# Key and value projections in 104 page steps in place of 112, and the new tokens' sequences in every second step

## The chip, the cores and the metric

The kernel runs on one core of one Trainium2 chip. The metric is the device time of one launch in microseconds (us); lower is better. Three runs of the kernel before took 3085.87, 3099.41 and 3099.41 us, so the median is 3099.41 us.

## What is computed

One inference step of a two-layer decoder. Layer 0 mixes tokens by differential attention with ALiBi, layer 1 by causal pooling; both are followed by a SwiGLU feed-forward. The part that matters here is layer 0:

```python
q, k, v = diff_qkv(up, w_qkv[a])              # prompt: 16 meta + 256 tokens
...
qs, kn, vn = diff_qkv(us, w_qkv[a])           # samples: 8 sequences of 8 new tokens
k_past = cache_k[a, page_table].reshape(b_s, past_len, N_HEADS, 2, HEAD_DIM)
v_past = cache_v[a, page_table].reshape(b_s, past_len, N_HEADS, V_DIM)
o_s = diff_attend(qs, pos_new, ((k_past, v_past, pos_past), (kn, vn, pos_new)), lam, slopes)
```

The prompt attends to itself, head by head. Each sample sequence attends to 16 cached pages of 128 keys and values (1 MB of keys and 1 MB of values a page, gathered by a page table) and to its own new tokens. A head has two sub-heads of 128 features, whose softmaxes are combined as softmax1 - lambda * softmax2. All arithmetic is float32; the projections split each operand into a high and a low part and take three matmuls for one product.

## The kernel before

The program is written out by hand for each engine. TensorE (PE) is kept at work nearly all the time: query projections, then a **page stage** of 128 page steps (8 sequences x 16 pages, `for t in range(PAGES)`, L2116 on PE), then the output projection, the feed-forward of layer 0, layer 1 and its feed-forward. The change touches the page stage alone.

A page step t on PE does, in this order:

- `turn_keys(t, 0)` and `turn_keys(t, 1)` (L1946): 16 transposes of page t's keys into two PSUM banks, ps0 and ps1, four at a time. ScalarE (ACT, `keys_out` L963) copies ps0 and VectorE (DVE, `keys_out` L1410) copies ps1 to the tile keyT. A bank can be filled again only once it is copied.
- `turn_probs` (L1982), one transpose of the probabilities of an earlier page (t - 5).
- `scores(t)` (L1962): 32 small matmuls of the queries with keyT, once the last of the four copies has landed.
- `values(t - 6)` (L1993): 16 small matmuls with the cached values.

Between these stands other work:

- **Projections.** 16 blocks (8 heads, first keys then values) of 16 chunks each; a chunk is 6 matmuls of `project` (L1906). `KV_QUOTA` (L77) says how many chunks a step takes: seven steps a block, so 14 steps a head and 112 in all. The first chunk of a step stands between the two halves of `turn_keys`, the others behind `turn_probs`. In the step behind a block's last chunk (`KV_END`), `turn_block` (L1926) stands in that gap instead: DVE first scales the block (`kv_features`, L1341), PE turns it, and ACT and DVE copy the turned rows out (`kv_rows`, L1352 on DVE); only then may the next block's first chunk start. The weights come in 512 KB loads through a ring of three buffers, are split by ACT (L947) and by GpSimd (POOL, L782).
- **Prompt tiles.** Three tiles a head, spread over the 13 steps after the head's blocks are done: `tile_at` (L596) places tile n at KV_STEPS * (head + 1) + 1 + 4 * (n % 3), with scores at phase 0, biases on DVE at phase 1 (L1510), softmax, turn and values at phase 2 (`tile_join` L1527 on DVE), mean squares at phase 3, and at phase 4 the norm on DVE (`tile_normed`, L1545) and the turn back on PE (`tile_back`, L2108).
- **New tokens.** `NEW_AT` (L99) gives a sequence its step. In step t PE computes `new_scores` behind `values` (L2009, at the step's end), DVE adds the bias and finds the maximum. In step t + 1 ACT takes exponents, PE turns them (`turn_new_probs`, ahead of `scores`) and multiplies by the new values at the end (`new_values`, L2031). In step t + 2 DVE adds the result (`new_values`, L1471). All eight need the last block's keys and values.
- **Joining pairs** of sequences at steps 122, 124, 126, and features of the residual turned back at 124 to 127.

DVE's order within a step is fixed too: kv_features, the copy of the second bank's first half, `new_queries` (L1402), kv_rows, `add_values` (L1443, only where t % 4 is 2), new_values, tile biases or tile_join, tile_normed, then the copy of the second bank's second half, for which `scores` waits.

The SyncE (SP) queue issues the page loads in halves of 512 KB through a ring of 10 buffers. Four more become free once the projections are done (`MORE_FROM`, L136, at KV_STEPS * 8 + 3). POOL issues some other loads and the stores of the new keys and values.

Of the kernel before, what the change touches and what calls it, by code (L numbers as in the profile page):

```python
# [19 lines left out]
NB, NT = 8, 8  # L20
# [52 lines left out]

KV_BLOCKS = 2 * H
KV_RAW, KV_HI = 3, 2
KV_STEPS = 14
KV_QUOTA = (2, 2, 3, 2, 2, 3, 2)  # L77


def projections():  # L80


    chunks, ends = {}, {}
    for block in range(KV_BLOCKS):
        t, c = len(KV_QUOTA) * block, 0
        for n, count in enumerate(KV_QUOTA):
            chunks[t + n] = [(block, c + i) for i in range(count)]
            c += count
        ends[t + len(KV_QUOTA)] = block
    return chunks, ends  # L90


KV_AT, KV_END = projections()
KV_FIRST = {4 * block + c // 4: t for t, work in reversed(KV_AT.items()) for block, c in reversed(work)}
KV_LAST = {4 * block + c // 4: t for t, work in KV_AT.items() for block, c in work}


NEW_SEQ = (7, 0, 1, 2, 3, 4, 5, 6)
NEW_AT = {113 + n: n for n in range(NB)}  # L99
PAIR_AT = {122 + 2 * p: p for p in range(3)}  # L100
HX_AT = {124 + c: c for c in range(4)}
HX_BANKS = (4, 4, 4, 4) + 4 * (6, 7, 4)
# [32 lines left out]
PAGE_LOAD = {what: n for n, what in enumerate(IN_STEPS)}  # L135
MORE_FROM = PAGE_LOAD["k", KV_STEPS * H + 3, 0]  # L136
LESS_FROM = PAGE_LOAD["k", PAGES - 3, 0]
# [121 lines left out]
def trunk(nc, x_prompt, x_sample, cache_k, cache_v, state_pool, page_table, meta_tokens, mix_norm, ffn_norm,  # L259
# [5 lines left out]
    with ctx:  # L265
# [330 lines left out]
        def tile_at(t, phase):  # L596

            for n in range(TILES):
                if KV_STEPS * (n // 3 + 1) + PA0 + PHASES * (n % 3) + phase == t:
                    return n  # L600
            return None
# [262 lines left out]
        def _(act):  # L864
# [98 lines left out]
            def keys_out(t, g):  # L963

                act.wait_ge(kt_full, 4 * t + g + 1)
                if t:
                    act.wait_ge(s_full, t)
                act.activation(keyT[:, 512 * g:512 * g + 512], ps[g % 2][:, :], ACT.Copy)\  # L968
                    .then_inc(kt_act, 1)
# [20 lines left out]
            def new_exps(n):  # L990

                g = 4 * NB + n
                act.wait_ge(nmax, n + 1)
                act.activation(sc_new[n % 2][:, :], sc_new[n % 2][:, :], ACT.Exp, bias=neg_max(g),
                               accum_out=part_sum(g)).then_inc(nexp, 1)
                act.activation(shrink(g), neg_max(state_ahead(g)), ACT.Exp, bias=neg_max(g), scale=-1.0)\
                    .then_inc(nexp, 1)

            def new_probs_out(n):

                act.wait_ge(nt_full, n + 1)
                act.wait_ge(n_clear, 1)
                if n:
                    act.wait_ge(nv_done, n)
                src = ps[4][0:ROWS[2], P:2 * P].rearrange("p (m a x) -> p a m x", a=2, x=2 * NT)
                act.activation(aT_of(aT_new)[0:ROWS[2]], src, ACT.Copy).then_inc(nt_out, 1)
# [45 lines left out]
            def tile_features(n):  # L1052

                h, qt, r, _, _ = tile_of(n)
                act.wait_ge(pa_back, n + 1)
                act.activation(qT[:, 2 * h:2 * h + 2, P * qt:P * qt + r],
                               ps[6][:, 0:2 * P].rearrange("p (f x) -> p f x", f=2)[:, :, 0:r], ACT.Copy)\
                    .then_inc(pa_done, 1)
# [3 lines left out]
            for t in range(PAGES):  # L1062
                keys_out(t, 0)
                if t - 1 in NEW_AT:
                    new_exps(NEW_AT[t - 1])
                if t in KV_END:
# [8 lines left out]
                if tile_at(t, 4) is not None:  # L1075
                    tile_features(tile_at(t, 4))
                if t - 1 in NEW_AT:
                    new_probs_out(NEW_AT[t - 1])
                for n in range(2, 4 * KV_BLOCKS):
# [126 lines left out]
        def _(dve):  # L1206
# [195 lines left out]
            def new_queries(n):  # L1402

                if n > 1:
                    dve.wait_ge(n_full, n)
                for odd in range(2):
                    dve.tensor_scalar(qp_of(qp_new, odd), query_rows(NEW_SEQ[n], odd), 1.0, None, ALU.mult)\
                        .then_inc(qn_set, 1)

            def keys_out(t, g):  # L1410

                dve.wait_ge(kt_full, 4 * t + g + 1)
                if t:
                    dve.wait_ge(s_full, t)
                dve.tensor_scalar(keyT[:, 512 * g:512 * g + 512], ps[g % 2][:, :], 1.0, None, ALU.mult)\  # L1415
                    .then_inc(kt_dve, 1)
# [139 lines left out]
            for t in range(PAGES):  # L1556
# [4 lines left out]
                keys_out(t, 1)  # L1561
                if NEW_AT.get(t, 0):
                    new_queries(NEW_AT[t])
                if t in KV_END:
# [745 lines left out]
```

## Time and profile before

| | us |
|---|---|
| median of 3 runs | 3099.41 (3085.87 to 3099.41) |
| the profiled execution, its own time | 3087.13 |
| its span | 3085.3 |
| of it, PE busy | 3044.2 (99%) |
| DVE, ACT, POOL busy | 1498.7, 1062.0, 292.1 |
| granted TensorE clock | 0.998 |

The profile is of one execution, 1.83 us shorter in span than in time. Its page gives the whole; the page stage lies between 142 and 977 us. There the views of use are the timeline of one engine (each row a group of equal instructions with its start and length, and in brackets the idle time before it and who ended it), the waits, and the table of windows, which gives busy times, granted clock, the busy share of the 16 DMA engines and what they moved in GB/s.

### The profile page before, as it was taken

The page shows a single profiled execution, that of the slowest core. Times are in us where ns is not written, and L with a number is a line of the kernel's source. Part 1 is how long each engine was busy: PE and PEld are TensorE (multiplying, and loading weights), DVE is VectorE, ACT ScalarE, POOL GpSimd, SP SyncE. Part 2 cuts the span into 40 slices and gives each one's busy share as a digit, 9 for nine tenths or more (in the row PEclk, how much of TensorE's full clock was granted, in tenths as well). Part 3 has the DMA queues.
Part 4 walks back from the last instruction along what each step waited for, and adds up shares of the span by engine and source line. Part 5 has one row for each costly group of instructions (what it writes and reads, how often), then busy time and mean ns, then how long its engine had stood idle before and what let it go on. Part 6 is the DMA issues. An engine that isn't in the chain of part 4 may idle for free.

```text
span 3085.3 us, 60346 instructions
## 1 busy us (share of the span) xinstructions
PE 3044.2 (99%) x25478; PEld 2908.3 (94%) x25478; DVE 1498.7 (49%) x2166; ACT 1062.0 (34%) x1503; POOL 292.1 (9%) x233
## 2 busy tenths in 40 slices
PE   9999999999989999999999999999999999999998
PEld 9988888888867999999999999998999999999998
DVE  4434444444456554444444444456444544445445
ACT  4234443434434332323223222335332333333333
POOL 0032222222200210000000000023000000000002
PEclk9999999999999999999999999999999999999999
DMA  6499999999999454444444444443444444444442
GB/s 211 153 368 376 373 379 375 383 372 374 374 363 309 149 168 141 146 138 141 145 150 137 139 149 142 145 137 99 155 139 156 144 151 150 151 151 150 151 151 89
DMA packets 378809, 638.06 MB, mean 207 GB/s; under 512 B 15624, under 2 KB 261871, under 8 KB 377999
## 3 DMA queue, kind: packets, MB, share of 16 engines
q1 hardware_dynamic: 373984, 620.68, 57.9%
q0 software_dynamic: 3328, 11.24, 1.1%
q8 instruction: 204, 3.34, 0.5%
q10 hardware_dynamic: 1230, 2.29, 0.2%
q14 instruction: 63, 0.52, 0.0%
HBM read 625.37 MB, written 9.23 MB: 206 GB/s over the span
## 4 chain that ended last, share of the span: by engine, by line
PE 94%; DVE 3%; ACT 2%; issue 1%; POOL 0%; ACTq 0%; DVEq 0%; POOLq 0%
PE ps L1824 74%; PE ps L1953 7%; PE ps L1977 4%; PE ps L2002 4%; DVE halves L1217 1%; ACT halves L881 1%; PE ps L2104 1%; PE ps L2084 1%; PE ps L2260 1%; PE ps L1991 0%; PE ps L1934 0%; PE ps L1783 0%; DVE hid L1684 0%; PE ps L2038 0%; DVE hid L1679 0%
## 5 line engine op out<-in xcount | busy, mean ns | idle before, releaser
L1217 DVE TENSOR_TENSOR halves<-raw,halves 128x2048 fp32r<-128x2048 f32 x300 | 687.6, 2292 | 662.2 <-ACT halves L881 662.1
L881 ACT ACTIVATE halves<-raw 128x2048 fp32r<-128x2048 f32 x300 | 573.4, 1911 | 853.3 <-PE ps L1824 848.5
L1824 PE MATMUL ps<-yhi,halves 128*128 128x336 f32 x2816 | 650.1, 315 | 0.2 <-DVE halves L1217 0.2
L1824 PE MATMUL ps<-x1hi,halves 128*128 128x320 f32 x2816 | 620.0, 308 | 1.8 <-DVE halves L1217 1.8
L1824 PEld LDWEIGHTS ps<-yhi,halves 128*128 128x128 f32 x2816 | 482.5, 189 | 0.6 <-issue 0.5
L1824 PEld LDWEIGHTS ps<-x1hi,halves 128*128 128x128 f32 x2816 | 471.9, 188 | 2.5 <-issue 2.0
L1824 PE MATMUL ps<-ylo,halves 128*128 128x336 f32 x1408 | 445.3, 316 | 0.0
L1824 PE MATMUL ps<-x1lo,halves 128*128 128x320 f32 x1408 | 434.2, 308 | 0.0
L1824 PE MATMUL ps<-hid_wide,halves 128*128 128x336 f32 x2112 | 328.7, 316 | 0.2
L1824 PEld LDWEIGHTS ps<-hid_wide,halves 128*128 128x128 f32 x2112 | 324.1, 189 | 2.9 <-issue 2.9
L1824 PE MATMUL ps<-hid_dense,halves 128*128 128x320 f32 x2112 | 313.3, 309 | 2.9 <-DVE hT L1708 2.9
L1824 PEld LDWEIGHTS ps<-hid_dense,halves 128*128 128x128 f32 x2112 | 309.2, 188 | 5.4 <-DVE halves L1217 5.4
L968 ACT ACTIVATE keyT<-ps 128x512 f32<-128x512 f32 x256 | 153.0, 598 | 456.6 <-PE ps L1953 456.6
L1415 DVE TENSOR_SCALAR keyT<-ps 128x512 f32<-128x512 f32 x256 | 176.7, 690 | 212.8 <-PE ps L1953 212.6
L1824 PEld LDWEIGHTS ps<-ylo,halves 128*128 128x128 f32 x1408 | 266.3, 189 | 0.1
L1824 PEld LDWEIGHTS ps<-x1lo,halves 128*128 128x128 f32 x1408 | 264.1, 188 | 0.1
L1824 PE MATMUL ps<-xhi,halves 128*128 128x336 f32 x1020 | 235.9, 316 | 1.6 <-DVE halves L1217 1.3
L1953 PEld LDWEIGHTS ps<-ident,raw 128*128 128x128 f32 x1600 | 179.0, 141 | 41.0 <-issue 37.7
L817 POOL TENSOR_SCALAR ug<-hT,gains 128x336 f32<-128x336 f32 (+1 forms) x32 | 40.8, 1286 | 1862.1 <-DVE hT L1708 1862.1
L1708 DVE TENSOR_TENSOR hT<-hT,ps 128x336 f32<-128x336 f32 (+1 forms) x352 | 162.7, 492 | 109.9 <-PE ps L1824 109.7
L1953 PE MATMUL ps<-ident,raw 128*128 128x128 f32 x1600 | 212.7, 276 | 3.1 <-ACT keyT L968 3.1
L782 POOL TENSOR_TENSOR kv_lo<-kv_raw,kv_hi 128x1024 fp32r<-128x1024 f32 x62 | 146.8, 2368 | 605.6 <-ACT kv_hi L947 605.6
(238 smaller groups left out, 3225.1 us busy)
## 6 DMA issues: line engine op xcount, KB each, us to landing
raw<-in_w_gate_up_dram SPq DMA_DIRECT2D x176, 1024.0 KB, 5.1
raw<-in_cache_k_dram SPq DMA_DIRECT2D x200, 512.0 KB, 7.0
raw<-in_cache_v_dram SPq DMA_DIRECT2D x194, 512.0 KB, 7.4
raw<-in_w_down_dram SPq DMA_DIRECT2D x88, 1024.0 KB, 5.0
kv_raw<-in_w_qkv_dram SPq DMA_DIRECT2D x64, 512.0 KB, 7.8
page<-in_cache_v_dram SPq DMA_DIRECT2D x62, 512.0 KB, 7.8
page<-in_cache_k_dram SPq DMA_DIRECT2D x56, 512.0 KB, 7.4
raw<-in_w_qkv_dram SPq DMA_DIRECT2D x16, 1024.0 KB, 5.8
```

What stands on the lines that cost most here:

```text
L782: pool.tensor_tensor(kv_lo[n % KV_RAW][:, :], kv_raw[n % KV_RAW][:, :], kv_hi[n % KV_HI][:, :].bitcast(F32), ALU.subtract).then_inc(kv_spl ...
L817: pool.tensor_scalar(ug[:, c, c0:T], hT[:, c, c0:T], gain_of(k, c), None, ALU.mult).then_inc(norm_f, 1)
L881: act.activation(whi[t][:, :], raw[r][:, :], ACT.Copy).then_inc(hi_ready[t], 1)
L968: act.activation(keyT[:, 512 * g:512 * g + 512], ps[g % 2][:, :], ACT.Copy)\
L1217: dve.tensor_tensor(wlo[t][:, :], raw[r][:, :], whi[t][:, :].bitcast(F32), ALU.subtract)\
L1415: dve.tensor_scalar(keyT[:, 512 * g:512 * g + 512], ps[g % 2][:, :], 1.0, None, ALU.mult)\
L1708: dve.tensor_tensor(h, h, ps[4 + e][:, 0:w], ALU.add).then_inc(bank_free[4 + e], 1)
L1824: mm = pe.matmul(out, l, r, start=first and n == 0, stop=last and n == 2)
L1953: mm = pe.transpose(ps[g % 2][:, P * e:P * e + P], src[:, P * c:P * c + P], ident)
L1977: mm = pe.matmul(ps[2][32 * b:32 * b + 32, 0:PAGE], q_strip(i, a, b), keyT[:, P * j:P * j + P], start=(a == 0), stop=(a == 3), skip_group_ ...
L2002: mm = pe.matmul(ps[3][32 * b:32 * b + 32, 0:VD], aT_strip(aT[v % 4], h), src[:, VD * b:VD * b + VD], start=(v % GROUP == 0 and a == 0), s ...
L2084: mm = pe.matmul(ps[6 + j][0:r, 0:ke], qT[:, 2 * h + j, P * qt:P * qt + r], kTh[h % 2][:, j, 0:ke], start=True, stop=True)
```

## The change

```diff
-KV_STEPS = 14
-KV_QUOTA = (2, 2, 3, 2, 2, 3, 2)
+KV_STEPS = 13
+KV_QUOTAS = ((2, 3, 2, 3, 2, 2, 2), (3, 2, 3, 3, 2, 3))
 def projections():
     chunks, ends = {}, {}
+    t = 0
     for block in range(KV_BLOCKS):
-        t, c = len(KV_QUOTA) * block, 0
-        for n, count in enumerate(KV_QUOTA):
-            chunks[t + n] = [(block, c + i) for i in range(count)]
-            c += count
-        ends[t + len(KV_QUOTA)] = block
+        c = 0
+        for count in KV_QUOTAS[block % 2]:
+            chunks[t] = [(block, c + i) for i in range(count)]
+            t, c = t + 1, c + count
+        ends[t] = block
     return chunks, ends
-NEW_AT = {113 + n: n for n in range(NB)}
+NEW_AT = {106 + 2 * n: n for n in range(NB)}
```

A key block takes seven steps still, a value block six. So a head takes 13 steps, and the last 24 of the 128 steps have no projections where 16 had none. The prompt tiles follow by `KV_STEPS`, the weight loads and splits by the quotas, and the four extra page buffers come with page 107 in place of 115. New scores stand in steps 106, 108, ..., 120 in place of 113 to 120. In the changed file all lines behind L83 are one further down. Two places show what moves.

DVE, before: a tile's norm (L1549) in one step, and in the next the scaled value block (L1350) with its turned rows (L1362, L1364), around step 28.

```order
L1415 TENSOR_SCALAR keyT<-ps 128x512
L1549 SCALAR_TENSOR_TENSOR pa_o<-ps,pa_n,subln 128x256
L1415 TENSOR_SCALAR keyT<-ps 128x512
L1425 SCALAR_TENSOR_TENSOR sc_126<-cst,ps 128x128
L1431 TENSOR_REDUCE run<-sc_126 128x1
L1433 SCALAR_TENSOR_TENSOR run<-run 128x1
L1350 TENSOR_TENSOR vTh<-ps,r_80 128x336 x2
L1415 TENSOR_SCALAR keyT<-ps 128x512
L1362 TENSOR_SCALAR v_tm_116<-ps 128x2x128
L1364 TENSOR_SCALAR v_new<-ps 80x128
L1415 TENSOR_SCALAR keyT<-ps 128x512
```

DVE, the change, step 26: the value block and the norm of a tile's third part (now L1550).

```order
L1351 TENSOR_TENSOR vTh<-ps,r_80 128x336 x2
L1416 TENSOR_SCALAR keyT<-ps 128x512
L1363 TENSOR_SCALAR v_tm_116<-ps 128x2x128
L1365 TENSOR_SCALAR v_new<-ps 80x128
L1448 SCALAR_TENSOR_TENSOR o_all<-o_all,run,ps 128x256
L1550 SCALAR_TENSOR_TENSOR pa_o<-ps,pa_n,subln 128x256
L1416 TENSOR_SCALAR keyT<-ps 128x512
```

The norm now stands in the same step as the block's end, behind its rows.

PE, before: step 120, one of eight that take both the turn and values of one sequence (L2029, L2038) and the scores of the next (L2022).

```order
L1953 MATMUL ps<-ident,raw_51 128x128 x16
L1991 MATMUL ps<-ident,sc_127 128x128
L2029 MATMUL ps<-ident,sc_new_130 80x128
L1977 MATMUL ps<-keyT,qp_last 32x128 x16
L2002 MATMUL ps<-raw_52,aT_122 32x256 x8
L2038 MATMUL ps<-v_new,aT_new 32x256 x8
L2022 MATMUL ps<-k_new,qp_new 32x80 x16
```

PE, the change: steps 116 and 117 of the same stretch.

```order
L1954 MATMUL ps<-ident,raw_51 128x128 x16
L1992 MATMUL ps<-ident,sc_126 128x128
L1978 MATMUL ps<-keyT,qp_last 32x128 x16
L2003 MATMUL ps<-raw_52,aT_122 32x256 x8
L2023 MATMUL ps<-k_new,qp_new 32x80 x16
L1954 MATMUL ps<-ident,raw_53 128x128 x16
L1992 MATMUL ps<-ident,sc_127 128x128
L2030 MATMUL ps<-ident,sc_new_131 80x128
L2114 MATMUL ps<-ident,pa_o 128x128 x2
L1978 MATMUL ps<-keyT,qp_last 32x128 x16
L2003 MATMUL ps<-page_110,aT_123 32x256 x8
L2039 MATMUL ps<-v_new,aT_new 32x256 x8
```

What one step did is now in two, and neither has a projection in it.

## Rows read from the trace of the kernel before

**Rows 1.** Windows: length, busy us and count by engine, clock, DMA share, GB/s

```profile
142.20:863.10 720.90, 719.88 (x9059) 618.87 (x9056) 322.82 (x751) 287.92 (x693) 189.84 (x136) 1.00 1.00 370
863.10:935.10 72.00, 60.93 (x1084) 47.45 (x1080) 39.93 (x128) 27.18 (x92) 5.51 (x10) 1.00 1.01 359
870.00:880.00 10.00, 8.15 (x153) 6.72 (x155) 6.12 (x18) 3.74 (x11) 0.00 (x0) 1.00 1.02 322
890.00:900.00 10.00, 8.71 (x136) 6.52 (x135) 4.79 (x18) 4.71 (x17) 1.63 (x3) 1.00 1.04 412
```

**Rows 2.** PE's timeline (start us, length us): where steps 8, 9, 10 start

```profile
185.08 1.09 PE L1953 MATMUL ps<-ident,raw 128*128 128x128 f32 x8
...
190.80 1.09 PE L1953 MATMUL ps<-ident,raw 128*128 128x128 f32 x8
...
197.44 0.33 PE L1953 MATMUL ps<-ident,page 128*128 128x128 f32 x1
```

**Rows 3.** PE's timeline: steps 113 to 124 start, and inside step 116

```profile
869.02 1.09 PE L1953 MATMUL ps<-ident,raw 128*128 128x128 f32 x8
...
874.91 1.09 PE L1953 MATMUL ps<-ident,raw 128*128 128x128 f32 x8
...
882.12 1.09 PE L1953 MATMUL ps<-ident,page 128*128 128x128 f32 x8
...
890.97 1.09 PE L1953 MATMUL ps<-ident,page 128*128 128x128 f32 x8
892.40 1.10 PE L1953 MATMUL ps<-ident,page 128*128 128x128 f32 x8 [0.34 <-ACT keyT L968]
...
894.33 1.08 PE L1977 MATMUL ps<-keyT,qp_last 128*32 128x128 f32 x32 [0.61 <-DVE keyT L1415]
...
896.06 1.08 PE L2038 MATMUL ps<-v_new,aT_new 80*32 80x256 f32 x16
896.93 0.77 PE L2022 MATMUL ps<-k_new,qp_new 128*32 128x80 f32 x32
897.63 0.55 PE L1953 MATMUL ps<-ident,raw 128*128 128x128 f32 x3
...
905.41 1.09 PE L1953 MATMUL ps<-ident,raw 128*128 128x128 f32 x8
...
913.00 1.10 PE L1953 MATMUL ps<-ident,page 128*128 128x128 f32 x8
...
921.49 1.04 PE L1953 MATMUL ps<-ident,raw 128*128 128x128 f32 x8
...
928.09 1.09 PE L1953 MATMUL ps<-ident,raw 128*128 128x128 f32 x8
...
935.05 1.09 PE L1953 MATMUL ps<-ident,page 128*128 128x128 f32 x8
...
940.74 1.09 PE L1953 MATMUL ps<-ident,page 128*128 128x128 f32 x8
...
946.97 0.27 PE L1953 MATMUL ps<-ident,raw 128*128 128x128 f32 x1
```

**Rows 4.** DVE's timeline: a tile's biases and the key copy, step 118

```profile
908.13 0.87 DVE L1515 SCALAR_TENSOR_TENSOR pa_s<-cst,ps 128x256 f32<-128x256 f32 x2
908.91 0.69 DVE L1415 TENSOR_SCALAR keyT<-ps 128x512 f32<-128x512 f32 x1
```

**Rows 5.** DVE's timeline: a value block's last row copy, step 42, and a tile's norm

```profile
406.84 0.28 DVE L1364 TENSOR_SCALAR v_new<-ps 80x128 f32<-80x128 f32 x1
407.04 0.47 DVE L1447 SCALAR_TENSOR_TENSOR o_all<-o_all,run,ps 128x256 f32<-128x256 f32 x1
...
899.96 0.47 DVE L1549 SCALAR_TENSOR_TENSOR pa_o<-ps,pa_n,subln 16x256 f32<-16x256 f32 x1
```

**Rows 6.** PE's timeline: the first chunk behind `turn_probs` in step 42

```profile
407.22 0.39 PE L1824 MATMUL ps<-xhi,kv_hi 128*128 128x336 f32 x1
```

**Rows 7.** Waits, the stage's end: who waited for whom, us in total, times, longest

```profile
PEld ps L2002 <- DMA raw<-in_cache_v_dram: 0.5, 1, 0.5
```

## The prediction
> **What bounds the kernel now.** I read the table of windows first, then PE's timeline step by step, then DVE's for the steps that are longer than their work, and last the waits on loads.
>
> The windows say that the page stage is two stages. From 142.2 to 863.1 us, the 112 steps with projections, PE is busy for 719.88 of 720.90 us [rows 1]. In the ten steps behind them, 863.1 to 935.1, it is busy for 60.93 of 72.00 us, so it idles 15% of the time; the granted clock is 1.00 in both, the full 2.4 GHz [rows 1]. So a projecting step costs what PE issues, and a step without projections costs its work and a wait.
>
> How large each is, PE's timeline tells. Step 8 (two chunks) lasts 190.80 - 185.08 = 5.72 us, step 9 (three chunks) 197.44 - 190.80 = 6.64 us [rows 2]. A chunk is thus 0.92 us, and a step stripped of its chunks would be 5.72 - 2 x 0.92 = 3.88 us of pure PE work. Now step 116, which has no chunk and no tile work on PE, but a turn, new values and new scores: it lasts 897.63 - 890.97 = 6.66 us. Its last two parts are 896.93 - 896.06 = 0.87 us (new values) and 897.63 - 896.93 = 0.70 us (new scores) [rows 3]. Without them it is 6.66 - 0.87 - 0.70 = 5.09 us. The turn of the new probabilities lies inside a wait and costs nothing. So a **bare step** costs 5.09 us where its work is 3.88: 1.21 us of waiting. The two bracketed waits show where: 1.43 us pass from the first group of transposes to the second, which waits for ACT's copy of the first bank, and the scores wait for DVE's last copy [rows 3]. In a projecting step a chunk stands in each of these places and hides both.
>
> **The change, part by part.**
>
> *Eight more bare steps.* All 256 chunks, 16 turned blocks and 24 tiles are still computed, so the chunks' 0.92 us are neither saved nor added. But steps 104 to 111 lose their cover: eight steps go from 3.88 to 5.09 us. That is 8 x 1.21 = **+9.7 us**. Bounds: half of it, 4.9 us, if other work were to hide one of the two waits; 9.7 if none does. The order says that new scores and values stand behind the scores, so they hide neither, and I take 9.7.
>
> *Collisions in the tail.* I call a collision what a bare step costs beyond 5.09, plus 0.70 if it has new scores and 0.87 if it has new values. From the starts [rows 3], with 863.1 for the start of step 112 [rows 1]: step 112 0.8 (the last block's turn), 113 0.1, 114 0.55, 115 2.2, 116 0, 117 1.1, 118 0.9, 119 1.8, 120 0, 121 1.0; together 8.5. They come from a tile part or from a DVE that is still at something else when the last key copy is due. In step 118 that copy starts only at 908.91, 3.50 us into the step, behind the biases of 0.87 us [rows 3, 4]. After the change a sequence's queries and new values fall on even steps for DVE and its turn on odd ones. Same tile parts, new places: 104 gets 112's 0.8 and 0.2 for the tile turned back there; 105 is as 113 (0.1); 107 and 111 are as 115 and 119 less 0.6 each, since DVE has no new queries and values ahead of the softmax there (1.6 and 1.2); 109 and 113 as 117 and 121 less a little (0.9 and 0.9); the even steps 106, 110, 114 have biases together with t % 4 = 2, as 118 (0.4, 0.9, 0.8); 115 and 118 keep 0.6 and 0.2. Together 8.6. So spreading the sequences gains in the odd steps what the biases cost in the even ones: **+0.1 us**. Bounds: -8.5 (all collisions gone) to +4 (each of the four odd tile steps as dear as before, and the even ones added).
>
> *Steps 122 to 127* lose the last tile. Step 122 lasts 5.69 us and step 123 6.23 us [rows 3], 0.60 and 1.14 above a bare one. The tile's biases and its softmax, turn and values are most of that: **-1.6 us**, between 0 and -1.7.
>
> *A new meeting.* In the 14-step pattern a head's last tile is normed and turned back in the step before a value block ends; with 13 it falls into that very step. On DVE the norm then stands behind the block's scale and rows. In step 42 the last row copy starts at 406.84 and DVE is free at about 407.04; the norm takes 0.47 us, so it would end at 407.51, where PE reaches the place at 407.22 [rows 5, 6]. PE waits 0.3 to 0.35 us with the next block's first chunk and the scores queued behind it. Where t % 4 is 2 the running sum of values (407.04 in step 42) goes first and the wait is 0.75. Six such steps have projections: 26, 39, 52, 65, 78, 91; of them 26 and 78 have t % 4 = 2. 4 x 0.35 + 2 x 0.75 = **+2.9 us**. No row shows the meeting itself: at least 0 (PE may hide it), at most 6 x 0.75 = 4.5. It can't gain, since it removes no wait.
>
> *At no cost:* denser chunks. Weight groups are still split two steps or more after their load is issued, as before, and PE's busy share of 719.88 in 720.90 us shows that no split was late [rows 1]. On SP each weight load still stands behind the page loads of the step in which its buffer comes free, so no page waits longer for its turn. Fewer pages a head make the loads lighter: 13 steps of pages in place of 14 for the same projections. If that cover were gone, each late group would stall PE at its first chunk.
>
> Sum: 9.7 + 0.1 - 1.6 + 2.9 = **+11.1 us**. Against the profiled execution, 3087.13 us, that is 3098.2. That execution is 12.3 us below the median of the runs shown, whose two levels are 3085.87 and 3099.41; against the median it is 3110.5. No row tells on which level the changed kernel's median will lie, so I take the middle, **3104.4 us**, and hold to the difference of 0.36%. A measurement of this kernel can tell about 0.5% from no change.
>
> **The rivals.**
>
> *The loads bind the tail (slower).* A bare step eats four half pages, 2.097 MB. At the tail's mean step after the change (18 steps of 5.09, eight times 1.57 and 8.6 give 112.8 us, or 6.27 a step) that asks for 335 GB/s. The DMA engines are busy all the time in both stages (share 1.00 and 1.01) and the rate was 322 GB/s in one 10 us window and 412 in another [rows 1]. If 322 held through the last 24 steps, each would cost 6.5 us, 156.3 in all, where the sum has 112.8 and some 36.4 behind it, 149.2: 7.1 us more, so +18.2, 3105.3 on the profile's level or 3117.6 on the median's, slower by 0.59%. It decides below 335 GB/s. For it: the stage's only wait on a load, 0.5 us, is at its very end, so loads have little to spare there [rows 7]. Against: 322 fell where POOL loads the prompt's rows, while 412 held two steps later.
> The Trainium skill (DMA: Bandwidth & Descriptors, Specifications) gives about 358 GB/s as the HBM limit of one core; by that rule no step could be under 5.86 us, the steps from 122 on would grow, and the sum would be about +14. Trace and rule differ here, since 370 GB/s held for 720.9 us and 412 for 10 [rows 1], so I don't take the rule for a bound.
>
> *The spread pays (no change).* If the sequences in every second step end all collisions, the sum is 9.7 - 8.5 - 1.6 + 0 = -0.4 us, 3086.7. For it: in step 116, with queries and new values but no tile part, DVE is not late. Against: in the change the biases still meet queries and new values in steps 110 and 114. Even this does not reach 0.5% (15.5 us), for all collisions together are 8.5.
>
> **How the numbers follow.** Forecast 0.67, loads 0.20, spread 0.13. Of the forecast 0.10 goes to slower, as 11.1 us and some 4 us of error can pass 15.5; of the loads 0.18; together 0.28. Faster needs runs that fall on different levels: 0.04, from the spread. No change: 0.68. The range: from 3091, which is the lower level with +5, to 3118, which is the loads' case on the median. Within the forecast alone it is 3093 to 3115.
>
> **What would show it.** In the changed kernel's timeline, steps 104 and behind without tile parts should last 5.8 us (new scores) and 5.95 (new values), and steps 0 to 103 should shrink by some 31 us less 3 against the 112 before. DVE's tile norm should start behind the row copies in steps 26, 39, and so on, with PE waiting 0.3 to 0.8 us for it; there were no waits for the norm of that size among projecting steps before. I am wrong if the waits list PE or weight loads behind a page load by more than 2 us, if bare steps are much shorter than 5.8, or if PE waits for a split of projection weights.

## The result, and the profile after

The changed kernel takes 3102.02 us (median of 16 runs, 3099.30 to 3110.89) where the kernel before took 3095.01 us on the same chip (16 runs, 3085.70 to 3112.06). The ratio is 1.0031, 95% interval 1.0018 to 1.0044: a little slower, within the 0.5% that the prediction called no change. It had forecast 3104.4 us and +0.36%. The profiled executions lie further apart: 3102.15 us now, 3087.13 before. Why the medians differ by 7 us and the profiles by 15 is what most of the experiments are about.

The page's first part for the changed kernel, and its windows over steps 0 to 103 (projections), steps 104 to 121, and three pieces of step 114 (us, busy us and count by engine in the order PE, PEld, DVE, ACT, POOL, then clock, DMA share, GB/s):

```profile
span 3100.3 us, 60346 instructions
PE 3047.6 (98%) x25478; PEld 2908.0 (94%) x25478; DVE 1494.4 (48%) x2166; ACT 1064.4 (34%) x1503; POOL 292.3 (9%) x233
```

```profile
142.09:834.37 692.28, 689.74 (x8537) 593.97 (x8536) 301.95 (x718) 276.33 (x662) 189.96 (x136) 1.00 0.98 361
834.37:951.84 117.47, 97.84 (x1607) 75.49 (x1608) 58.82 (x171) 43.00 (x131) 6.08 (x11) 0.99 0.99 363
900.00:902.00 2.00, 1.34 (x11) 0.95 (x9) 1.82 (x6) 1.19 (x3) 0.00 (x0) 1.00 1.01 373
902.00:904.00 2.00, 0.93 (x20) 0.96 (x24) 1.46 (x5) 0.47 (x3) 0.00 (x0) 0.80 1.02 408
904.00:906.00 2.00, 2.00 (x33) 1.53 (x29) 0.35 (x1) 0.41 (x3) 0.00 (x0) 0.50 1.03 412
```

Against [rows 1], the projecting steps shrank from 720.90 us (112 steps) to 692.28 us (104 steps), by 28.6 us; the stretch behind them up to step 122 grew from 72.00 us (10 steps) to 117.47 us (18 steps), by 45.5. In that stretch PE is now busy for 97.84 of 117.47 us, so it idles 17%. In step 114 the granted clock is at 0.50 between 904 and 906 us, the lower level of 1.2 GHz; PE had been busy for 2.27 of the 4 us ahead. Nothing of that kind stood in the tail before, at 1.00 throughout [rows 1].

PE's timeline of the changed kernel (start us, length us, in brackets the idle time before): step 116, which has new scores and no tile part, and the new scores of step 120.

```profile
913.88 1.04 PE L1954 MATMUL ps<-ident,raw 128*128 128x128 f32 x8
915.25 1.10 PE L1954 MATMUL ps<-ident,raw 128*128 128x128 f32 x8 [0.34 <-ACT keyT L969]
...
917.18 1.08 PE L1978 MATMUL ps<-keyT,qp_last 128*32 128x128 f32 x32 [0.72 <-DVE keyT L1416]
918.05 1.07 PE L2003 MATMUL ps<-raw,aT 128*32 128x256 f32 x16
918.92 0.77 PE L2023 MATMUL ps<-k_new,qp_new 128*32 128x80 f32 x32
919.61 1.09 PE L1954 MATMUL ps<-ident,raw 128*128 128x128 f32 x8
...
943.08 0.72 PE L2023 MATMUL ps<-k_new,qp_new 128*32 128x80 f32 x27
945.41 0.34 PE L2023 MATMUL ps<-k_new,qp_new 128*32 128x80 f32 x5 [1.61 <-issue]
```

Step 116 lasts 919.61 - 913.88 = 5.73 us, of which new scores 0.7: a bare step of 5.03 us with the two waits of [rows 3], for ACT's copy and for DVE's last one. In step 120 PE stops for 1.61 us in the middle of 32 equal matmuls, and the trace names nothing that it waits for ("issue"). PE's waits from step 104 to the stage's end (us in total, times, longest), as the changed kernel has them:

```profile
PE ps L1978 <- DVE keyT L1416: 10.9, 16, 1.6
PE ps L1954 <- ACT keyT L969: 7.9, 23, 0.3
PE ps L2023 <- issue: 1.6, 1, 1.6
...
PE ps L2003 <- DMA page<-in_cache_v_dram: 0.8, 2, 0.5
```

The waits for key copies are 18.8 us. The kernel before has 10.0 from its step 112 to the stage's end (line numbers one lower), and no gap in the new scores:

```profile
PE ps L1953 <- ACT keyT L968: 5.1, 15, 0.3
PE ps L1977 <- DVE keyT L1415: 4.9, 6, 1.5
```

So eight more bare steps added 8.8 us of them.

The new meeting stands in DVE's timeline of step 39, the norm (L1550) behind both row copies, and PE's turn of the normed tile (L2114) behind it:

```profile
394.96 0.42 DVE L1363 TENSOR_SCALAR v_tm<-ps 128x256 f32<-128x256 f32 x1
395.30 0.28 DVE L1365 TENSOR_SCALAR v_new<-ps 80x128 f32<-80x128 f32 x1
395.50 0.47 DVE L1550 SCALAR_TENSOR_TENSOR pa_o<-ps,pa_n,subln 128x256 f32<-128x256 f32 x1
```

```profile
395.63 0.27 PE L1992 MATMUL ps<-ident,sc 128*128 128x128 f32 x1
396.02 0.44 PE L2114 MATMUL ps<-ident,pa_o 128*128 128x128 f32 x2
```

The Trainium skill's limit of about 358 GB/s for one core (DMA: Bandwidth & Descriptors, Specifications), which the prediction set aside, is passed here again: 412 GB/s from 904 to 906 us, and 363 on the mean of the 117 us.

### The profile page after: what moved, and what is told of

It reads as the page before. It is cut to its first block, busy times and chain, and to the rows that moved or that the text cites. A ratio compares the mean times of both kernels' runs of the same rounds, so it can differ in the third digit from the quotient of the medians.

```text
span 3100.3 us, 60346 instructions
## 1 busy us (share of the span) xinstructions
PE 3047.6 (98%) x25478; PEld 2908.0 (94%) x25478; DVE 1494.4 (48%) x2166; ACT 1064.4 (34%) x1503; POOL 292.3 (9%) x233
## 4 chain that ended last, share of the span: by engine, by line
PE 92%; DVE 3%; ACT 2%; issue 1%; DMA 0%; POOL 0%; ACTq 0%; SPq 0%; DVEq 0%; POOLq 0%
PE ps L1825 74%; PE ps L1954 7%; PE ps L1978 4%; PE ps L2003 3%; DVE halves L1218 1%; ACT halves L882 1%; PE ps L2105 1%; PE ps L2085 1%; PE ps L2261 0%; DVE keyT L1416 0%; PE ps L1992 0%; PE ps L1935 0%; ACT keyT L969 0%; DMA page<-in_cache_v_dram 0%; DVE hid L1685 0%
```

## Experiments

Four groups of questions: the parts of the change (1 to 3), what covering the waits gives (4), what makes runs of one kernel differ (5 to 8), and the change with page traffic halved (9 to 12). "The stage" is counted from the first key transpose to the first matmul of the output projection: 840.7 us in the profile of before, 857.6 in that of after.

**1. The projections alone.**

```
-NEW_AT = {106 + 2 * n: n for n in range(NB)}
+NEW_AT = {113 + n: n for n in range(NB)}
```

> The changed kernel with the new tokens' sequences back in consecutive steps 113 to 120: the shorter key and value projections alone. Theory (eight more steps without projection chunks at 5.09 us in place of 3.88 us of matmul work; the spread of the new tokens is worth nothing): steps 0 to 104 as in the changed kernel (692.3 us), steps 104 to 122 eight bare steps (40.7 us) and then the kernel before's 71.9 us, 112.6 us in place of the changed kernel's 117.5 us where its half-clock stretch and its 1.61 us gap do not come, so 0 to 5 us under the changed kernel and +0.2 to +0.4% over the kernel before. Rival (the spread pays: every second step with new tokens lets the copies catch up): 5 to 12 us over the changed kernel. Rival (page loads bind the tail): the same time as the changed kernel, with TensorE waiting on page loads in steps 104 to 112.

Measured: 3106.05 us (12 runs, 3104.26 to 3112.26), 1.0040 of the kernel before (1.0022 to 1.0057). Steps 0 to 103 take 692.3 us as expected, the rest of the expectation failed: steps 104 to 121 take 122.1 us, not 112.6, and the time is 4.0 us over the changed kernel, between the theory (0 to 5 under) and the first rival (5 to 12 over). PE's waits say why:

```profile
PE ps L1978 <- DVE keyT L1416: 8.9, 15, 1.1
PE ps L1954 <- ACT keyT L969: 7.9, 23, 0.3
PE ps L2023 <- issue: 4.7, 3, 2.8
```

The copies' waits are 16.8 us, two less than in the changed kernel; the gaps inside the new scores (L2023) are three, 4.7 us together, and behind the longest the clock stood at half from about 948 to 955 us. In this profile, with sequences in a row, the gaps are more. Whether the spread is worth something without them was open until experiment 12.

**2. The norm ahead of the row copies.**

```
+early = t in KV_END and tile_at(t, 4) is not None
+if early:
+    tile_normed(tile_at(t, 4))
 if t in KV_END:
     kv_rows(KV_END[t])
...
-if tile_at(t, 4) is not None:
+if tile_at(t, 4) is not None and not early:
     tile_normed(tile_at(t, 4))
```

> The changed kernel with the tile's norm ahead of the row copies on VectorE in the steps that end a value block (26, 39, 52 and so on), so that the norm no longer waits behind them. Theory (the meeting of norm and row copies costs +2.9 us): steps 0 to 104 take 1.5 to 2.9 us less than the changed kernel's 692.3 us, the steps 26, 39, 52 come back to about 6.6 us from 6.9 to 7.5 us; the end comes as much earlier, 0 to 3 us under the changed kernel. Rival (the meeting costs nothing, since the row copies set the step): within 0.5 us in steps 0 to 104, or longer, since the row copies now come 0.4 us later. Rival (page loads set the stage's end): steps 0 to 104 shorter, the stage's end unmoved.

Measured: steps 0 to 103 take 690.08 us, 2.2 less. Steps 26, 39, 52, 65, 78, 91 go from 7.33, 6.93, 7.48, 6.93, 7.33, 6.93 us to 6.72, 6.72, 7.14, 6.72, 6.72, 6.72. All runs: 3100.76 us, 1.0025 (1.0008 to 1.0042), 1.3 us under the changed kernel, which the medians alone would not show. The term was there and was 2.2 us where the prediction had 2.9: 0.61 us in each of steps 26 and 78, where it had 0.75, and 0.21 to 0.34 in the others, where it had 0.35. In step 39 of this run DVE's norm is at 393.66, ahead of the row copies (394.05, 394.38), and PE's turn follows the one ahead of it at once:

```profile
394.38 0.27 PE L1995 MATMUL ps<-ident,sc 128*128 128x128 f32 x1
394.49 0.38 PE L2117 MATMUL ps<-ident,pa_o 128*128 128x128 f32 x2
```

**3. The projections in 96 steps.**

```
-KV_STEPS = 13
-KV_QUOTAS = ((2, 3, 2, 3, 2, 2, 2), (3, 2, 3, 3, 2, 3))
+KV_STEPS = 12
+KV_QUOTAS = ((3, 2, 3, 3, 2, 3), (3, 2, 3, 3, 2, 3))
```

> The projections in 96 steps (quotas 3, 2, 3, 3, 2, 3 in every block) in place of 104: eight more bare steps again, so the suspected cost twice; the tiles' norm no longer falls into the steps that end a value block. Theory (1.21 us of uncovered wait in each bare step): +9.7 us for eight steps, less 2.6 to 2.9 us for the meeting that is gone, so about +7 us (+0.2%) over the changed kernel and +0.5 to +0.7% over the kernel before; no TensorE wait on page loads within steps 96 to 120. Rival (page loads bind the tail, and the last page sets the stage's end): the pages are as many, so the stage ends when it did, 0 to +2 us, with waits of TensorE on loads. Rival (the changed kernel is slower through its half-clock stretch and its 1.61 us gap only): no more than +2 us.

Measured: 3111.74 us (9 runs), 1.0048 (1.0032 to 1.0064), 9.7 us over the changed kernel by the medians; by the profiles the stage takes 864.3 us, 6.7 more, where about 7 were expected. The 857.6 us that this compares with have the half clock of step 114 in them; against experiment 6, the same stage without it (855.8 us), it is 8.5. PE's waits for copies in the tail are 16.1 + 10.6 = 26.7 us, 7.9 more for eight more steps, where the first eight gave 8.8:

```profile
PE ps L1978 <- DVE keyT L1416: 16.1, 24, 1.1
PE ps L1954 <- ACT keyT L969: 10.6, 31, 0.3
```

The cost is steady, about 1 us of wait for each step that loses its chunks. No wait on a page lay within steps 96 to 120; at the stage's end 1.3 us did.

**4. The two waits covered by values.**

```
+LATE = range(105, 124)
...
 turn_keys(t, 0)
...
+late = valued_in(t - 1) if t - 1 in LATE else []
+for v in late:
+    values(v, (0,))
 turn_keys(t, 1)
...
+for v in late:
+    values(v, (1,))
 scores(t)
-for v in valued_in(t):
+for v in valued_in(t) if t not in LATE else []:
     values(v)
```

On DVE, the sums of these values move behind the scores of their step.

> The changed kernel with the values of steps 105 to 123 put into the next step's two waits: four heads between the two halves of the keys' transposes, four ahead of the scores (each 0.54 us of matmuls). Theory (the two waits of a bare step, 1.21 us together, are what it costs): the steps 105 to 121 lose 0.8 to 1.1 us each, 14 to 19 us in all, and the time falls by that up to the point from which page loads bind: the tail's DMA share is 0.82 to 1.03 by windows of 8 us and 0.97 on the mean, so loads can only come some 4 to 6 us sooner, and the fall is 4 to 8 us, with the rest turned into waits on page loads at the stage's end. Rival (page loads bind the tail already): within 2 us of the changed kernel. Rival (the bare steps are held by ACT's and VectorE's chain itself, not by what TensorE does in the waits): the waits only move, within 2 us too, but with no wait on page loads.

Measured: 3101.95 us, 1.0023 (1.0008 to 1.0038), level with the changed kernel. Step 122 starts 9.25 us sooner after step 0, and the stage ends only 1.9 us sooner (855.7). The waits:

```profile
PE ps L2010 <- DMA raw<-in_cache_v_dram: 3.1, 5, 0.7
PE ps L1961 <- DMA page<-in_cache_k_dram: 2.3, 1, 2.3
PE ps L1985 <- DVE keyT L1419: 2.2, 10, 0.5
PE ps L2031 <- issue: 2.1, 1, 2.1
PE ps L1961 <- ACT keyT L972: 1.4, 4, 0.3
PE ps L2010 <- DMA page<-in_cache_v_dram: 1.2, 3, 0.7
...
PE ps L1961 <- DVE keyT L1419: 0.9, 1, 0.9
```

18.8 us of waits for copies became 4.5, 14.3 less, as the theory said, and page loads are waited for 6.6 us in place of 0.8. But only 9.25 us of that reached step 122, with 2.3 us of the page waits and a gap of 2.1 us ahead of it, and 1.9 us the stage's end, where 4 to 8 were expected. Even these 1.9 us are not clear: the profile compared with has the half clock of step 114, and against experiment 6, whose tail is the same without it, step 122 comes 7.6 us sooner and the stage's end 0.1. By the total the first rival has it right, within 2 us of the changed kernel; but pages did not bind already, as they were waited for 0.8 us there. They bind as soon as the copies' waits are gone.

**5 and 6. PE kept busy between the feed-forward phases** (5 in the kernel before, 6 in the changed one). In the profile of the experiment with the norm first, the clock was at half from 2098.2 to 2128.9 us. The rows around its start, and behind them the same place of the kernel before, where it fell for less than 4 us:

```profile
2094.00:2096.00 2.00, 0.53 (x5) 0.27 (x3) 1.56 (x3) 1.26 (x2) 1.74 (x2) 1.00 0.00 0
2096.00:2098.00 2.00, 1.38 (x12) 1.42 (x13) 0.15 (x1) 0.23 (x1) 0.00 (x0) 1.00 0.04 8
2098.00:2100.00 2.00, 2.00 (x12) 2.00 (x11) 0.95 (x2) 0.68 (x2) 0.00 (x0) 0.54 0.00 0
```

```profile
2084.00:2086.00 2.00, 0.84 (x7) 0.87 (x8) 0.52 (x1) 0.05 (x1) 0.28 (x1) 1.00 0.00 0
2086.00:2088.00 2.00, 2.00 (x12) 2.00 (x12) 0.51 (x1) 0.45 (x1) 0.00 (x0) 0.56 0.03 8
...
2090.00:2092.00 2.00, 2.00 (x19) 2.00 (x19) 1.02 (x2) 1.02 (x3) 0.00 (x0) 1.00 0.00 0
```

```
+def hold(n):
+    take("pb", 5, 0)
+    for _ in range(n):
+        pe.matmul(ps[5][:, 0:P], ones[:, :], ones[:, :], start=True, stop=True)
 ffn(0, "f0", U_F0, 0, lambda d: d and rows_out(2, "ut", tiles, banks, range(3 * d - 3, 3 * d)))
+hold(2)
 row_means(2, tiles)
 rows_out(2, "ut", tiles, banks, range(9, 12))
+hold(9)
```

> The kernel before with dummy matmuls of the ones tile (2 before the row means, 9 after the last row transposes) where TensorE waits between the two feed-forward phases, at 2080 to 2086 us. Theory (the runs of one kernel differ by how long the granted clock stays at half after TensorE's waits there: not at all in the changed kernel's profile, 3.4 us in that of before, 29 us in that of the experiment with the norm first, whose time after the stage's end is 13 us longer): the runs come together at 3085 to 3089 us, median 3087 us in place of 3095 us. Rival (half-clock stretches fall anywhere, and the ones seen at this place are chance): median 3093 to 3097 us, spread as before.

> The changed kernel with the same dummy matmuls between the feed-forward phases. Theory (the half clock at that place hides part of the change's price, since it took more from the runs of the kernel before, median 9.8 us over the lowest, than from those of the changed kernel, 2.7 us): median 3098 to 3101 us, 12 to 15 us (0.39 to 0.48%) over the kernel before with the same dummy matmuls, near the sum of my terms (11.1 us) plus what the half clock and the instruction gap take in the tail (3.2 us). Rival (the price is 7 us, the difference of the medians): 5 to 9 us between the two.

Measured: before with it 3093.80 us (12 runs, 3084.38 to 3101.21), 0.9997 (0.9980 to 1.0013) of the kernel before; after with it 3101.22 us (3098.30 to 3104.29), 1.0026 (1.0014 to 1.0039). The half clock at that place is in neither profile any more, and the longest runs are gone, but both theories failed: the median of before did not come down, and the two differ by 7.4 us; both rivals' numbers hold. The profile shows why. The twelve runs of the kernel before with this edit fall into two groups: five at 3084.4 to 3086.4, five at 3093.6 to 3095.7, all with a mean granted clock of 0.999, and two above at 0.997. The profiled one is of the upper group, and its tail differs from [rows 3]: steps 112 to 121 take 81.4 us in place of 71.9, 3.4 us of them at the half clock (from 910.3 us, behind the longest gap). PE's waits and timeline there:

```profile
PE ps L2022 <- issue: 5.7, 5, 2.3
PE ps L1977 <- DVE keyT L1415: 4.5, 6, 1.2
PE ps L1953 <- ACT keyT L968: 4.4, 13, 0.3
```

```profile
906.87 0.46 PE L2022 MATMUL ps<-k_new,qp_new 128*32 128x80 f32 x14
909.65 0.57 PE L2022 MATMUL ps<-k_new,qp_new 128*32 128x80 f32 x18 [2.33 <-issue]
```

The gap runs from 907.33 to 909.65. Among the DMA packets of the trace, a 16 KB instruction load starts at 907.18 and takes 1.07 us; the gap ends 1.4 us after it has landed. (In the changed kernel's step 120 the load lands at 944.01 and the gap ends at 945.41.) The same load starts when PE has issued some 21,950 instructions here and some 21,770 in the profile without gaps. So it reads as PE having run out of instructions. All of the page stage's gaps of over 0.6 us without a releaser ("issue" in the views) bear this out: in the ten profiles with full loads there are eighteen, in nine of the ten (the kernel before has none), and each ended 1.2 to 1.7 us after such a load had landed. The loads took 1.0 to 1.3 us, the median of a whole run being 1.0 to 1.1; what was late was their start. That it was late because page loads fill the DMA engines (share 0.97 to 1.03 in the 4 us ahead of sixteen of the eighteen loads, 0.78 and 0.70 ahead of the last two of this profile) was then a guess, for experiment 9.

**7. Dummy transposes in the tail's waits.**

```
+def fill(n, t, taken):
+    pe.wait_ge(s_out, t)
+    pe.wait_ge(pt_out, taken)
+    for _ in range(n):
+        pe.transpose(ps[2][:, 3 * P:4 * P], ones[:, :], ident)
...
+elif 105 <= t < 124:
+    fill(4, t, t - TURN_LAG)
 turn_keys(t, 1)
...
+if 105 <= t < 122 and all(tile_at(t, p) is None for p in (0, 2, 4)):
+    fill(4, t, t - TURN_LAG + 1)
 scores(t)
```

> The changed kernel with the dummy matmuls between the feed-forward phases and with four dummy transposes in each of the two waits of the steps 105 to 123 (0.11 us each, the second wait only where no tile work lies in it). Theory (the half clock of 3.4 us at step 114 comes from TensorE's waits there): no half clock in steps 104 to 127, 1 to 2 us under the run with dummy matmuls between the phases alone; the waits for copies fall by about 0.4 us each, since the dummies stand in them, and no step becomes shorter by that. Rival (the dummies delay the transposes and scores behind them): 0 to 4 us slower than that run.

Measured: 3103.46 us, 1.0033 (1.0021 to 1.0045), 2.2 us over the run with the first edit alone, so the rival holds. No half clock lay in steps 104 to 127, but none lay there in the profile of that other run either, so the half clock of step 114 is not settled by this. The dummies are instructions too: gaps without a releaser came to 4.2 us, and PE waited 4.4 us for ACT's copy of the probabilities, ahead of the dummies.

**8. The cover on the kernel before**, the edit of 4 with range(113, 124) and `hold`.

> The kernel before with the values of steps 113 to 123 put into the next step's two waits and with the dummy matmuls between the feed-forward phases. In the changed kernel the same cover brought step 122 forward by 9.3 us, of which 7.3 us came back as waits on page loads up to the stage's end. Theory (page loads bind the stage's end once the waits are covered): keyT waits of 10.0 us in the tail fall to some 3 us, step 122 comes 4 to 6 us sooner, and the first matmul of the output projection 0 to 2.5 us sooner, so 3084 to 3087 us and level with or just under the kernel before with dummy matmuls alone. Rival (TensorE alone binds): 4 to 7 us under it. Rival (later frees of the value pages delay the loads): 1 to 4 us over it.

Measured: 3091.48 us (3088.94 to 3095.20), 0.9990 (0.9975 to 1.0005) of the kernel before: level with it. The waits for copies fell from 10.0 to 2.7 us as expected, and this run's profile has 7.7 us of gaps in the new scores, 1.8 us of waits on pages, and the half clock from 909.4 to 916.3 us, from the end of the longest gap on. Step 122 comes 3.8 us later than in the kernel before, where 4 to 6 us sooner was expected, and no expectation has the time right. The gaps hide what the cover is worth.

**9 to 12. Page traffic halved.** The kernel before with `hold`, the changed kernel with `hold`, that with the cover of 4, and that with the sequences of 1; in all four the tail's page halves are loaded to half their width, so these kernels leave out half of those pages' data and serve for their times alone:

```
-sp.dma_start(pages[slot], src[:, 1024 * half:1024 * half + 1024]).then_inc(page_full[slot], 16)
+wide = 512 if had is not None and at >= (113 if kind == "k" else 113 - VALUE_LAG) else 1024
+sp.dma_start(pages[slot][:, 0:wide], src[:, 1024 * half:1024 * half + wide])\
+    .then_inc(page_full[slot], 16)
```

(105 in place of 113 in the last three.)

> The kernel before with dummy matmuls between the feed-forward phases, and with the page halves of keys from 113 and values from 107 on loaded to half their width (the other half of the tile keeps an older page; all of TensorE's work stays). In the run before, with full pages, the times fell into two groups at the same granted clock, 3084 to 3086 us and 3094 to 3096 us, and the profiled run of the slow group had 5.7 us of gaps inside the new tokens' scores that end about 1.1 us after a 16 KB instruction load lands. Theory (TensorE's instruction loads queue behind page loads, which keep the DMA engines at a share of 0.97 to 1.03): with the page traffic halved the gaps go, all runs at 3082 to 3087 us, no group at 3094. Rival (the gaps come from TensorE's dense runs of small matmuls alone, whatever the DMA does): both groups stay.

> The changed kernel with the same dummy matmuls between the phases and the same halved page loads (keys from 105, values from 99). Theory (bare steps cost 1.21 us each whatever the loads do): the 1.6 us gap in the new scores and the waits on pages at the stage's end (0.6 to 0.8 us) go, 3095 to 3098 us, and 10 to 13 us over the kernel before with halved loads, where the sum of my terms is 11.1 us. Rival (page loads bind the tail): 5 us or more under 3098 us, and less than 8 us over the kernel before with halved loads.

> The changed kernel with covered waits (values of steps 105 to 123 in the next step's two waits), dummy matmuls between the phases and halved page loads. With full loads the cover brought step 122 forward by 9.3 us and the output projection by 1.9 us only. Theory (the page loads took the rest back): 12 to 16 us under the changed kernel with halved loads, 3080 to 3085 us, with keyT waits of about 4.5 us in place of 18.8 us. Rival (the stage's end has a chain of its own behind the last scores): 2 to 5 us under it.

> The changed kernel with the new tokens in consecutive steps 113 to 120, dummy matmuls between the phases and halved page loads. With full loads it took 4 us more than the changed kernel, with 5.4 us of gaps without a releaser in the tail in place of 2.1 us. Theory (the spread is worth nothing in itself and only spares instruction gaps): within 2 us of the changed kernel with halved loads. Rival (steps with new tokens in a row hold up ACT and VectorE): 3 to 6 us over it.

Measured (9 runs of the second, 11 of each other):

| | median us | runs from, to | profiled us | stage us |
|---|---|---|---|---|
| before, halved loads | 3085.47 | 3084.64, 3088.22 | 3084.86 | 840.35 |
| after, halved loads | 3097.68 | 3096.33, 3099.72 | 3097.66 | 852.71 |
| after, cover, halved loads | 3087.42 | 3084.63, 3090.01 | 3085.15 | 840.64 |
| after, sequences in a row, halved loads | 3096.72 | 3095.97, 3098.28 | 3096.76 | 852.24 |

The first theory held: no run of before lies at 3094 any more, though four pass the expected 3087 by up to 1.2 us, and no profile of the four has a gap of over 0.6 us without a releaser, where nine of ten with full loads have. Among the 31 runs of the kernel before with full loads that were taken beside these, 11 lie at 3093.9 us or above, but only three of them with a mean clock of 0.998 or more; so the times alone would not settle it, and the profiles carry the argument. All that this edit takes away is page traffic (DMA share 0.76 in place of 0.99 from 815 us to the stage's end, in the kernel before). The changed kernel is now 12.2 us slower by the medians and 12.36 by the stage, against a sum of terms of 11.1. Windows of the kernel before and the changed kernel, both with halved loads, over the projecting steps, the steps up to 122, and the rest of the stage:

```profile
142.19:863.16 720.97, 719.95 (x9059) 618.95 (x9056) 322.87 (x751) 287.91 (x693) 189.85 (x136) 1.00 0.99 369
863.16:935.09 71.93, 60.83 (x1084) 47.37 (x1080) 39.91 (x128) 27.17 (x92) 5.51 (x10) 1.00 0.72 221
935.09:982.54 47.45, 42.68 (x572) 31.67 (x569) 27.25 (x75) 22.58 (x64) 2.75 (x5) 1.00 0.61 190
...
142.54:834.84 692.30, 689.75 (x8538) 593.98 (x8535) 301.99 (x718) 276.12 (x662) 189.79 (x136) 1.00 0.98 360
834.84:948.54 113.70, 95.66 (x1610) 73.98 (x1607) 58.91 (x171) 42.98 (x131) 6.08 (x11) 1.00 0.68 214
948.54:995.25 46.71, 41.62 (x568) 31.00 (x564) 25.02 (x65) 20.82 (x56) 2.20 (x4) 1.00 0.62 200
```

The changed kernel's waits for copies are those with full loads, 10.9 and 7.9 us.

The cover now brings the stage's end forward by 12.1 us, where full loads let through 1.9; the medians, at 10.3 us, fell short of the 12 to 16 expected, the profiled pair, at 12.5, did not. It covers 19 steps, not the eight alone that lost their chunks. Its waits for copies:

```profile
PE ps L1987 <- DVE keyT L1421: 2.9, 11, 0.7
PE ps L1963 <- ACT keyT L974: 1.4, 4, 0.3
PE ps L1963 <- DVE keyT L1421: 0.9, 1, 0.9
```

And sequences in a row are level with the spread (0.5 us by the stage, 1.0 by the medians, both the other way than experiment 1): the spread is worth nothing by itself, in tails without gaps.

No version with full loads was shown to beat the kernel before.

## Why the prediction was right, and where its sizes were off

**What bounds the stage** was read rightly. A projecting step costs what PE issues and a bare one its work and two waits. The cover with halved loads shows it as cause: with values in the two places, and their sums on DVE behind the scores, the stage gives 12.1 us back.

**The terms**, from the pair with halved loads, which is free of gaps and half clock in the stage:

| | predicted us | measured us |
|---|---|---|
| steps 0 to 103 now, less steps 0 to 111 before | -28.1 | 692.30 - 720.97 = -28.67 |
| of it the meeting | +2.9 | +2.2 (experiment 2) |
| steps 104 to 121, less 112 to 121 before | +40.8 | 113.70 - 71.93 = +41.77 |
| steps 122 to the stage's end | -1.6 | 46.71 - 47.45 = -0.74 |
| sum | +11.1 | +12.36 |

The first row is -8 x 3.88 + 2.9, the third 8 x 5.09 + 0.1. Eight more bare steps added 8.8 us of waits for copies, against 9.7. The tail of 113.70 us, less 18 x 5.09 and 8 x 1.57, leaves 9.5 us of collisions, where the prediction counted 8.6 from 8.5: the spread moved them and ended none, as it said. With that, the third row was sized 0.9 us too low. Of steps 122 to 127, step 123 lost its tile part (6.22 to 5.24 us), but step 124 grew from 5.55 to 6.03: PE now comes sooner than DVE's first key copy there and waits 0.25 us for it, which the term of -1.6 had not counted; -0.7 came of it. New-score steps without tile parts last 5.73 us (116) against 5.8 forecast; new-value steps 6.10 (121) against 5.95.

**What the sum left out.** With full loads the stage is 16.9 us longer in the profile of after than in that of before, 4.5 more than with halved loads. Most of it stands in steps 104 to 121, which take 117.47 us there and 113.70 with halved loads. Step 120 went from 5.79 to 7.69 us by its gap of 1.61. That gap is no chance of one run: it is in the profiles of experiments 2 and 6 too, step 120 at 7.69 us in both. Step 114 went from 6.46 to 8.13 with the half clock. The rest is 0.2 us in steps 118 and 119 and, from step 122 to the stage's end, 47.85 us in place of 46.71, with 0.8 us of page waits (the kernel before: 47.85 in place of 47.45). Behind the stage the profile of after is 1.8 us shorter, without the half clock that before has at 2086 us; so 15 us remain. The prediction stated the clock as 1.00 in the tail and had no word on instruction loads.

**Why the medians are only 7 us apart.** The step of the prediction on two levels, 3085.87 and 3099.41, asked on which the changed kernel would lie, and took the middle since no row could tell. The runs of the kernel before seem to be a mixture: without gaps at 3085, with them at 3094 (one profile of each shows this), and longer still with a mean clock of 0.994 to 0.997. Its median, 3095.01, lies between, near the 3093.3 that the prediction's middle amounts to; the changed kernel is nearer to its own lowest time (2.7 us under the median; 9.3 us before). With `hold` in all four, full loads add 8.3 us to the median of before (3085.47 to 3093.80) and 3.5 to that of after (3097.68 to 3101.22), which takes the 12.2 us to 7.4; the two pairs ran on different chips, so this is rough. By the means of the 16 runs the two kernels are 9.3 us apart. So the terms were right to about 1 us each, but a sum that was 4 us short of the profiles' difference and a spread of runs that favours the changed kernel offset each other, and the forecast of 3104.4 us came within 2.4 us. That it came so near is partly luck: no term of the prediction stands for either.

**The rivals.** "The loads bind the tail" fell for this change: no more than 0.8 us of waits on pages, and 363 GB/s on the mean of steps 104 to 121, where it needed less than 335. Its price was also too low by some 4 us: it set 36.4 us for steps 122 to 127, for which no row stands; the kernel before takes 33.9 us for them (935.05 to 968.93), before the last tile is off. But it was nearer than the 0.20 suggests in one sense: the moment that the tail gets shorter, the pages bind (experiment 4: 9.25 us gained up to step 122, at most 1.9 kept at the stage's end). "The spread pays" fell as it was put, by ending collisions (experiment 12). It may pay in another way, which experiment 1 points to and its one profile does not show: with sequences in every second step PE stood less in gaps without a releaser (1.6 us in the new scores against 4.7).

**Open:** what makes the instruction loads start late in one run of the kernel before and not in another, with the same code up to there, and why halved page traffic ends it; and whether the half clock of step 114 follows from PE's waits there, since it was absent in three other profiles with the same waits.

## What to carry to other kernels

A step that loses its filler costs its two waits, not nothing: count what PE did in each wait before work is drawn together, and price a bare step from one that the trace already holds. Then ask what binds next once the waits are covered; here the DMA engines had less than 2 us to give in a stage where loads were waited for 0.8 us. And where medians of one kernel lie on two levels, find the place in the trace where they part before the levels are averaged: a pair of kernels with the disturbance taken away (here half the page traffic) gave the price of the change far more sharply, with runs within 3.6 us of each other, than 16 full runs of each, which spread over 12 and 26 us.

## What the runs showed of the hardware

- TensorE stood still without a releaser inside and between rows of small matmuls, for up to 2.9 us: five such gaps of over 0.6 us in one execution (experiment 5) and none in another of the same code up to that place (before). All eighteen of the page stage in ten profiles ended 1.2 to 1.7 us after a 16 KB instruction load of 1.0 to 1.3 us had landed; ahead of sixteen of these loads the DMA engines were full (share 0.97 to 1.03). With the tail's page traffic halved there were none in four profiles.
- In experiments 1, 5 and 8 the clock fell to its lower level at or behind the longest of these gaps (2.76, 2.33 and 2.85 us), for 6.8, 3.4 and 6.8 us.
- The granted clock went to its lower level for stretches of very different length behind much the same waits: about 3.4 us in the profile of before at 2086 us, none in that of after, and 30.7 us in experiment 2, whose time from the stage's end on was 13.7 us longer than that of the changed kernel (2114.31 and 2100.65 us).
